# A hybrid encoder block on eight cores: the first stage's row tiles transposed by DMA instead of by TensorE

## The chip, the cores and the metric

The kernel runs on the eight cores of one Trainium2 chip. The metric is the device time of the slowest core in microseconds. A core has the engines TensorE (PE in the profile, its weight loads PEld), VectorE (DVE), ScalarE (ACT), GpSimd (POOL) and SyncE (SP, which here only issues DMAs), and 16 DMA engines that all its queues share. Each core takes half of one of the four sequences: it computes keys and values for all 4096 positions of its sequence and everything else for its own 2048 positions. The cores exchange nothing.

## The reference

```
h = RMSNorm(x)                       # x: (4, 4096, 2048) float32
z = h @ W_in                         # q-latent 512 | kv-latent 512 | rope key 64 | conv gates and input 3 x 1024
A = attention(q, k, v)               # 8 heads, unmasked, q and kv from the normed latents
B = gate_b * conv3(gate_c * sc_h)
x = x + concat(RMSNorm(A), RMSNorm(B)) @ W_o
x = x + (silu(g) * val) @ W_down     # g, val = conv3(RMSNorm(x) @ W_up)
out = RMSNorm(x)
```

The change touches how the first line's `h` becomes an operand of the second line. A matmul on TensorE sums over the partitions, so `h`, computed with one position in each partition, must be laid out with the 2048 model dimensions in the partitions before it can be multiplied by `W_in`.

## The kernel before, in words

The program is a sequence of stages: kv (`kv_plan`, `pe_kv`, `act_kv`, `dve_kv`, `sp_kv`), in-projection (`pe_in`), attention, output projection, and two passes of the feed-forward part. Only the kv stage is changed. Every engine has its own in-order program, written out from the same list of steps; semaphores tie them together.

The kv stage walks over 33 row tiles of `xall`: 32 tiles of 128 positions and one of 4. For each tile:

- SP loads 1 MB of float32 rows into one of two buffers `xt` (L1390). The load of tile i waits until tile i-2 has been normed, as that frees its buffer.
- ACT squares and sums the rows (L795) and takes the root (L797). DVE takes the reciprocal (L1006) and writes the scaled rows as bf16 into one of three buffers `hsk` (L1012), which raises `hs_done`. This group is the step "head".
- PE transposes the 16 blocks of 128 by 128 into four PSUM banks (L539), ACT copies two banks to `hT` (L819) and DVE two (L1033). This group is the step "tail".

After every four tiles there are 512 new columns in `hT`, and seven "units" follow on PE: `r` (rope keys) and 0 to 3 (the latent), each of 16 matmuls of 512 columns (L570), then `d` (L563) and `n` (the sum of squares, L558). `kv_plan` puts two units behind each tail, so in PE's program a block of transposes stands between every two units. ACT and DVE evacuate the units (L827 to L839, L1042 to L1056) between their heads. `hT` holds 2048 columns and is filled ring-wise: `ring_free` says which unit must have been read before columns are written again. The eight PSUM banks are handed out in turn (`Turns`), to transposes and units alike; `filled` and `emptied` are their semaphores.

SP also loads a table `ktb` for each four tiles (L1404), and this load waits until unit `r` of the four tiles before has been evacuated by DVE (L1056). All these loads go through one queue of SP. GpSimd loads the weights of the stage at its start (L1374) and those of the next stage once tile 9 is in (L1377).

At the end of the stage PE goes straight into `pe_in` (L585), which reads all of `hT`.

Of the kernel before, what the change touches and what calls it, by code (L numbers as in the profile page):

```python
# [17 lines left out]
NOWN = 2048  # L18

E = 2052  # L20
GROUPS = [(0, 411), (411, 411), (822, 410), (1232, 410), (1642, 410)]
NT = 17
TILES = [(128 * t, 128) for t in range(16)] + [(2048, 4)]
# [59 lines left out]
def kv_plan(turns):  # L83


    steps = [("head", 0, None), ("head", 1, None)]
    todo, pending = [], []

    def pump(n):
        for u in pending:  # L90
            steps.append(("evac",) + u)
        pending.clear()
        for _ in range(n):
            if todo:
                kb, u = todo.pop(0)
                f = turns.take(ALL)
                steps.append(("unit", (kb, u), f))
                pending.append(((kb, u), f))

    for i in range(NXT):  # L100
        if i + 2 < NXT:
            steps.append(("head", i + 2, None))
        steps.append(("tail", i, [turns.take(ALL) for _ in range(4)]))
        pump(2)

        if i % 4 == 3:
            todo.extend((i // 4, u) for u in ("r", 0, 1, 2, 3, "d", "n"))
    while todo or pending:
        pump(1)
    return steps  # L110
# [83 lines left out]
def build(book):  # L194
# [68 lines left out]
    aC2 = aC1 + 16416  # L263
    aC3 = aC2 + 8224
    aD = aC3 + 8288
    aEnd = aD + 65664
    assert aEnd <= top, (aEnd, top)


# [19 lines left out]
    place[0] = aC3  # L289
    gbc = sb("gbc", [128, D], F32)  # L290
    place[0] = aD
    hT = sb("hT", [128, KC, E], BF16)

    place[0] = aA3
    win = [sb("win%d" % i, [128, KC, 128], BF16) for i in range(3)]
# [92 lines left out]
    def signal(name, step=1):  # L388
        return Signal(nc, book, name, step)
# [4 lines left out]
    filled = [nc.alloc_semaphore("bank_filled%d" % b) for b in range(8)]  # L394
    emptied = [nc.alloc_semaphore("bank_emptied%d" % b) for b in range(8)]
    ident_in = signal("ident_in", 16)
    ctab_in = signal("ctab_in", 16)
    const_set = signal("const_set")
    twin_in = signal("twin_in", 16)
# [143 lines left out]
    def pe_kv(pe):  # L543
        pe.wait_ge(const_set.sem, const_set.at("ident_bf"))
        for what, ix, f in plan_kv:
            if what == "tail":
                pe_transposes(pe, "kv", ix, tile_rows(ix), hsk[ix % 3], f)
            elif what == "unit":
                kb, u = ix
                if u == "r":  # L550
                    pe.wait_ge(wkv_in[4].sem, wkv_in[4].at())
                    for g in kv_tails[4 * kb + 3][1::2]:
                        pe.wait_ge(emptied[g.bank], g.turn)
                pe_wait_bank(pe, f)
                if u == "n":
                    for m in range(4):
                        pe.wait_ge(sqb_done.sem, sqb_done.at(kb, m))
                        mm = pe.matmul(ps[f.bank][:, :], ones_bf[:, :], sqb[:, m, :], start=m == 0, stop=m == 3)  # L558
                elif u == "d":
                    r = kv_units[kb, "r"]  # L560
                    pe.wait_ge(emptied[r.bank], r.turn)
                    pe.wait_ge(twin_in.sem, twin_in.at())
                    mm = pe.matmul(ps[f.bank][:, :], twin[:, :], kt[:, :], start=True, stop=True)  # L563
                else:
                    if kb == 0 and u != "r":
                        pe.wait_ge(wkv_in[u].sem, wkv_in[u].at())
                    c0 = 512 if u == "r" else u * 128
                    h0 = kv_cols(kb)
                    for k in range(KC):
                        mm = pe.matmul(ps[f.bank][:, :], wkv[:, c0 // 128, k, :], hT[:, k, h0:h0 + 512],  # L570
                                       start=k == 0, stop=k == KC - 1)
                mm.then_inc(filled[f.bank], 1)

    def pe_in(pe):
        for g in kv_tails[31][1::2] + kv_tails[32][1::2]:
            pe.wait_ge(emptied[g.bank], g.turn)
        pe.wait_ge(wq4_in.sem, wq4_in.at())
        n = 0
        for what, ix, f in plan_in:
            if what == "q":  # L580
                m, g = ix
                c0, cols = GROUPS[g]
                pe_wait_bank(pe, f)
                for k in range(KC):
                    mm = pe.matmul(ps[f.bank][:, 0:cols], wq4[:, k, m * 128:(m + 1) * 128], hT[:, k, c0:c0 + cols],  # L585
                                   start=k == 0, stop=k == KC - 1)
                mm.then_inc(filled[f.bank], 1)
            elif what == "qnorm":
                g = ix
                cols = GROUPS[g][1]  # L590
                pe_wait_bank(pe, f)
                pe.wait_ge(sqq_done.sem, sqq_done.at(3, g))
                for k in range(4):
                    mm = pe.matmul(ps[f.bank][:, 0:cols], ones_bf[:, :], sqq[g % 2][:, k, 0:cols],
                                   start=k == 0, stop=k == 3)
                mm.then_inc(filled[f.bank], 1)
            else:
                wi = n % 3
                pe.wait_ge(win_in[wi].sem, win_in[wi].at(n))
                for (c0, cols), fl in zip(GROUPS, f):  # L600
                    pe_wait_bank(pe, fl)
                    for k in range(KC):
                        mm = pe.matmul(ps[fl.bank][:, 0:cols], win[wi][:, k, :], hT[:, k, c0:c0 + cols],  # L603
                                       start=k == 0, stop=k == KC - 1)
                    mm.then_inc(filled[fl.bank], 1)
                n += 1
# [199 lines left out]
    def act_kv(act):  # L806
        for what, ix, f in plan_kv:
            if what == "head":
                act.wait_ge(x_in[ix % 2].sem, x_in[ix % 2].at(ix))
                rows = tile_rows(ix)  # L810
                act_norm(act, "kv", ix, xt[ix % 2][:rows, :], rows, hsk[ix % 3], kv_tails[ix - 3][3] if ix >= 3 else None)
            elif what == "tail":
                kb, t = ix // 4, ix % 4
                if t == 0 and ring_free(kb):
                    g = ring_free(kb)
                    act.wait_ge(filled[g.bank], g.turn)
                for q in range(2):
                    act.wait_ge(filled[f[q].bank], f[q].turn)
                    act.copy(hT[:, 4 * q:4 * q + 4, tile_cols(ix)], bank_block(f[q], 0, tile_rows(ix))).then_inc(  # L819
                        emptied[f[q].bank], 1)  # L820
            elif what == "evac":
                kb, u = ix
                if u == "n":
                    act.wait_ge(filled[f.bank], f.turn)
                    if kb:
                        act.wait_ge(kv_recip.sem, kv_recip.at(kb - 1))
                    act.activation(rsb[:, :], ps[f.bank][:, :], AF.Sqrt, scale=1.0 / 512, bias=EPS).then_inc(  # L827
                        emptied[f.bank], 1)
                elif u == "d":
                    act.wait_ge(filled[f.bank], f.turn)  # L830
                    act.copy(kropeT[:, kb * 512:(kb + 1) * 512], ps[f.bank][:, :]).then_inc(emptied[f.bank], 1)
                elif u != "r":
                    act.wait_ge(filled[f.bank], f.turn)
                    if kb:
                        act.wait_ge(kv_scaled.sem, kv_scaled.at(kb - 1, u))
                        g = kv_units[kb - 1, "n"]
                        act.wait_ge(filled[g.bank], g.turn)
                    act.activation(sqb[:, u, :], ps[f.bank][:, :], AF.Square).then_inc(sqb_done.up(kb, u), 1)
                    act.copy(ckvf[:, u, :], ps[f.bank][:, :]).then_inc(emptied[f.bank], 1)  # L839
# [175 lines left out]
    def dve_kv(dve):  # L1015
# [6 lines left out]
        for what, ix, f in plan_kv:  # L1022
            if what == "head":
                rows = tile_rows(ix)
                dve_norm(dve, "kv", ix, xt[ix % 2][:rows, :], rows, hsk[ix % 3], gbc, ix)
            elif what == "tail":
                kb, t = ix // 4, ix % 4
                if t == 0 and ring_free(kb):
                    g = ring_free(kb)
                    dve.wait_ge(filled[g.bank], g.turn)  # L1030
                for q in range(2, 4):
                    dve.wait_ge(filled[f[q].bank], f[q].turn)
                    dve.tensor_copy(hT[:, 4 * q:4 * q + 4, tile_cols(ix)], bank_block(f[q], 0, tile_rows(ix))).then_inc(  # L1033
# [347 lines left out]
            pool_ffn(pool, p)  # L1381


    def sp_kv(sp):
        for what, ix, f in plan_kv:
            if what == "head":
# [8 lines left out]
                if ix == 1:  # L1395
                    sp.dma_start(out=ctab[:, :], in_=ctab_d).then_inc(ctab_in.up(), 16)
                    sp.dma_start(out=twin[:, :], in_=twin_d).then_inc(twin_in.up(), 16)
                    sp.dma_start(out=msk[:, :], in_=emask).then_inc(msk_in.up(), 16)
            elif what == "tail" and ix % 4 == 2 and ix < 32:
                kb = ix // 4  # L1400
                if kb:
                    r = kv_units[kb - 1, "r"]
                    sp.wait_ge(emptied[r.bank], r.turn)
                sp.dma_start(out=ktb[:, :], in_=ktab[kb]).then_inc(ktb_in.up(kb), 16)  # L1404
# [227 lines left out]
```

## Time and profile before

| | |
|---|---|
| time, median of 3 runs | 3693.42 us (3693.26 to 3697.13) |
| the profiled execution's own time | 3693.86 us |
| its span (slowest core, core 5) | 3692.3 us |
| spans of the eight cores | 3684.4 to 3692.3 us |
| PE busy | 3590.4 us, 97% of the span |
| ACT busy | 1384.4 us, 37% |
| DVE busy | 1261.8 us, 34% |
| POOL busy | 310.1 us, 8% |
| PE's share of the chain that ended last | 93% |
| DMA's share of that chain | 3% |

Busy time counts instructions that compute; issuing a DMA is not counted. The chain that ended last is followed back from the last instruction of the core: at each step to what released it, or to the instruction before it on its engine. An average over the span says little about one stage, so what concerns the change is read from the first 268 us, in which the kv stage runs.

### The profile page before, as it was taken

How to read it: one execution, taken by the hardware profiler on the slowest of the kernel's cores; microseconds unless marked ns; L12 is line 12 of the kernel's file. 1: busy time of each engine (PE TensorE's matmuls, PEld its weight loads, DVE VectorE, ACT ScalarE, POOL GpSimd, SP SyncE). 2: the span in 40 equal slices, each digit the busy share in tenths (PEclk: the TensorE clock that was granted, in tenths of full speed). 3: DMA queues.
4: the chain of work that ended last, by engine and by line, in shares of the span. 5: the costliest groups of instructions: out<-in, count | busy, mean ns of one | idle time of the engine just before them, and what ended most of it. 6: DMA issues, size and time to landing. Idle time of an engine off the chain costs nothing.

```text
span 3692.3 us, 64289 instructions; the slowest of 8 cores (3684.4 to 3692.3 us)
## 1 busy us (share of the span) xinstructions
PE 3590.4 (97%) x25406; PEld 2208.3 (60%) x25406; DVE 1261.8 (34%) x1610; ACT 1384.4 (37%) x2144; POOL 310.1 (8%) x248
## 2 busy tenths in 40 slices
PE   5899999999999999999999999999999999999998
PEld 2445555677777777744466666654446666665444
DVE  4663434323222222156533333320004433332003
ACT  4652000466666666722244444420114444442001
POOL 0000000000000000000012222210002222121000
PEclk9999999999999999999999999999999999999999
DMA  8423322100000000746634644357655754334644
GB/s 206 160 90 63 57 47 46 30 2 2 2 2 2 2 2 2 132 123 164 177 69 81 103 78 78 71 115 158 133 128 147 179 101 81 75 75 81 143 79 123
DMA packets 89826, 314.42 MB, mean 85 GB/s; under 512 B 39864, under 2 KB 40248, under 8 KB 62392
## 3 DMA queue, kind: packets, MB, share of 16 engines
q0 software_dynamic: 22464, 168.31, 25.9%
q1 hardware_dynamic: 67072, 142.00, 12.7%
q8 instruction: 212, 3.47, 0.4%
q14 instruction: 78, 0.64, 0.1%
HBM read 428.24 MB, written 50.34 MB: 130 GB/s over the span
## 4 chain that ended last, share of the span: by engine, by line
PE 93%; DMA 3%; DVE 2%; ACT 1%; issue 1%; DVEq 0%; SPq 0%; ACTq 0%; POOLq 0%
PE psall L745 33%; PE psall L773 16%; PE psall L603 9%; PE psall L683 7%; PE psall L660 6%; PE psall L662 6%; PE psall L719 3%; PE psall L724 3%; DMA xt<-xall 2%; PE psall L570 2%; PE psall L585 2%; PE psall L633 1%; PE psall L625 1%; PE psall L619 1%; ACT hsk L795 1%
## 5 line engine op out<-in xcount | busy, mean ns | idle before, releaser
L745 PE MATMUL psall<-h2T,wu 128*128 128x342 bf16 x8448 | 1232.5, 308 | 5.3 <-DVE h2T L1226 4.4
L745 PEld LDWEIGHTS psall<-h2T,wu 128*128 128x128 bf16 x8448 | 818.3, 97 | 419.6 <-issue 6.0
L896 ACT ACTIVATE PT<-psall 128x768 bf16<-128x768 f32 (+1 forms) x768 | 568.4, 741 | 311.2 <-PE psall L662 303.1
L773 PE MATMUL psall<-wdn,actT 128*128 128x512 bf16 x2816 | 608.1, 379 | 0.0
L773 PEld LDWEIGHTS psall<-wdn,actT 128*128 128x128 bf16 x2816 | 275.5, 98 | 332.0
L660 PE MATMUL psall<-QhN,KhT 128*128 128x384 bf16 (+1 forms) x1536 | 460.9, 309 | 1.6 <-ACT PT L896 1.4
L662 PE MATMUL psall<-QhR,kropeT 128*128 128x384 bf16 (+1 forms) x1536 | 461.2, 309 | 0.0
L1235 DVE SCALAR_TENSOR_TENSOR tg<-ug,ctab,tg 128x1024 f32<-128x1024 f32 x88 | 113.0, 1284 | 766.5 <-ACT tg L964 766.5
L683 PE MATMUL psall<-Vh,PT 128*128 128x129 bf16 x4352 | 374.0, 220 | 0.1
L683 PEld LDWEIGHTS psall<-Vh,PT 128*128 128x128 bf16 x4352 | 306.5, 98 | 83.4 <-issue 0.9
L603 PE MATMUL psall<-hT,win 128*128 128x410 bf16 (+1 forms) x1920 | 334.1, 336 | 0.0
L958 ACT COPY uv<-psall 128x342 f32<-128x342 f32 x264 | 117.5, 445 | 495.1 <-PE psall L745 495.1
L603 PEld LDWEIGHTS psall<-hT,win 128*128 128x128 bf16 x1920 | 186.0, 97 | 147.9
L1358 POOL TENSOR_TENSOR actT<-tg,tv 128x1024 bf16<-128x1024 f32 x88 | 222.0, 2523 | 546.3 <-DVE tv L1237 546.3
L660 PEld LDWEIGHTS psall<-QhN,KhT 128*128 128x128 bf16 x1536 | 149.3, 97 | 62.5 <-issue 3.8
L662 PEld LDWEIGHTS psall<-QhR,kropeT 128*128 128x128 bf16 x1536 | 150.1, 98 | 55.8 <-issue 1.0
L570 PE MATMUL psall<-hT,wkv 128*128 128x512 bf16 x640 | 150.4, 395 | 9.0 <-DVE hT L1033 8.5
L968 ACT ACTIVATE tg<-tg 128x1024 f32<-128x1024 f32 x88 | 93.1, 1058 | 149.5 <-DVE tg L1237 149.5
L958 ACT COPY ug<-psall 128x342 f32<-128x342 f32 x264 | 107.2, 440 | 85.5 <-PE psall L745 85.5
L719 PE MATMUL psall<-wo,aT 128*128 128x512 bf16 (+1 forms) x544 | 128.5, 379 | 0.3 <-issue 0.3
L724 PE MATMUL psall<-wo,ycr 128*128 128x512 bf16 (+1 forms) x544 | 128.5, 379 | 0.0
L868 ACT COPY Cf<-psall 128x410 f32<-128x410 f32 (+1 forms) x40 | 20.0, 502 | 286.1 <-PE psall L603 280.6
(144 smaller groups left out, 2574.6 us busy)
## 6 DMA issues: line engine op xcount, KB each, us to landing
wu<-w_up POOLq DMA_DIRECT2D x88, 1024.0 KB, 8.9
wdn<-w_dn POOLq DMA_DIRECT2D x32, 1408.0 KB, 13.4
xt<-xall SPq DMA_DIRECT2D x32, 1024.0 KB, 6.2
xo<-xall SPq DMA_DIRECT2D x16, 1024.0 KB, 10.7
x_kept<-xo SPq DMA_DIRECT2D x16, 1024.0 KB, 11.3
win<-w_chb POOLq DMA_DIRECT2D x24, 512.0 KB, 5.5
wo<-w_o POOLq DMA_DIRECT2D x4, 2048.0 KB, 39.9
xb<-x_kept SPq DMA_DIRECT2D x32, 256.0 KB, 6.9
```

The costliest lines, as they stand in the source:

```text
L570: mm = pe.matmul(ps[f.bank][:, :], wkv[:, c0 // 128, k, :], hT[:, k, h0:h0 + 512], start=k == 0, stop=k == KC - 1)
L603: mm = pe.matmul(ps[fl.bank][:, 0:cols], win[wi][:, k, :], hT[:, k, c0:c0 + cols], start=k == 0, stop=k == KC - 1)
L660: pe.matmul(ps[a + u][:, 0:n], KhT[hb][:, kc * 128:(kc + 1) * 128], QhN[hb][:, c0:c0 + n], start=True, stop=False)
L662: mm = pe.matmul(ps[a + u][:, 0:n], kropeT[:, kc * 128:(kc + 1) * 128], QhR[hb][:, c0:c0 + n], start=False, stop=True)
L683: mm = pe.matmul(sums_of(f, g)[:, t, :], PT[m % NPT][:, u, 128 * t:128 * t + 128], Vh[hb][:, kc, 0:129], start=kc == 0 and t == 0, stop=False)
L719: mm = pe.matmul(ps[fa.bank][:rows, :], aT[:, k, c0:c0 + rows], wo[:, fb, k, :], start=k == 0, stop=k == 7)
L724: mm = pe.matmul(ps[fb_.bank][:rows, :], ycr[oi % 2][:, k, 0:rows], wo[:, fb, 8 + k, :], start=k == 0, stop=k == 7)
L745: mm = pe.matmul(ps[fl.bank][:, 0:n], wu[wi][:, half, k, :], h2T[:, k, c0:c0 + n], start=k == 0, stop=k == KC - 1)
L773: mm = pe.matmul(ps[fl.bank][:, :], actT[:, c, t * 128:(t + 1) * 128], wdn_at(p, fb * NQ + q)[:, i, :], start=c == 0, stop=c == NUP - 1)
L896: act.activation(PT[slot][:, :, 0:n], psall[:, a:a + 2, 0:n], AF.Exp, scale=SCALE).then_inc(exp_done.up(m), 1)
L958: act.copy(ub[ui][:, c0:c0 + n], ps[fl.bank][:, 0:n]).then_inc(emptied[fl.bank], 1)
L1358: pool.tensor_tensor(actT[:, J, :], tg[:, :], tv[:, :], ALU.mult).then_inc(act_done.up(p, J), 1)
```

## The change

The 32 full tiles are transposed by one DMA each, from `hsk` straight into `hT`, issued on SP's queue. The tile of 4 positions is still transposed by PE. Rows of `hT` are 2064 columns long instead of 2052.

- `sp_transpose` waits for the normed tile, for the transposing DMA before it to have landed (so there is never more than one in flight), and every ring turn for the unit whose columns it overwrites.
- ACT's head of tile i waits for the transpose of tile i-3, which frees the `hsk` buffer, where it waited for PE's last transposes of that tile.
- PE's unit `r` waits for the fourth tile's transpose (`hT_in`) where it waited for the copies out of PSUM.
- The copies of ACT and DVE for these tiles, and their PSUM turns, are gone.

```diff
-        steps.append(("tail", i, [turns.take(ALL) for _ in range(4)]))
+        steps.append(("tail", i, [turns.take(ALL) for _ in range(4)] if i == NXT - 1 else None))
...
-    hT = sb("hT", [128, KC, E], BF16)
+    hT = sb("hT", [128, KC, EP], BF16)
...
             if what == "tail":
-                pe_transposes(pe, "kv", ix, tile_rows(ix), hsk[ix % 3], f)
+                if ix == NXT - 1:
+                    pe_transposes(pe, "kv", ix, tile_rows(ix), hsk[ix % 3], f)
...
-                    for g in kv_tails[4 * kb + 3][1::2]:
-                        pe.wait_ge(emptied[g.bank], g.turn)
+                    pe.wait_ge(hT_in.sem, hT_in.at(4 * kb + 3))
...
-                act_norm(act, "kv", ix, xt[ix % 2][:rows, :], rows, hsk[ix % 3], kv_tails[ix - 3][3] if ix >= 3 else None)
-            elif what == "tail":
-                kb, t = ix // 4, ix % 4
-                if t == 0 and ring_free(kb):
-                    g = ring_free(kb)
-                    act.wait_ge(filled[g.bank], g.turn)
+                if ix >= 3:
+                    act.wait_ge(hT_in.sem, hT_in.at(ix - 3))
+                act_norm(act, "kv", ix, xt[ix % 2][:rows, :], rows, hsk[ix % 3], None)
+            elif what == "tail" and ix == NXT - 1:
...
+    def sp_transpose(sp, i):
+
+        sp.wait_ge(hs_done.sem, hs_done.at("kv", i))
+        if i:
+            sp.wait_ge(hT_in.sem, hT_in.at(i - 1))
+        if i % 4 == 0 and ring_free(i // 4):
+            g = ring_free(i // 4)
+            sp.wait_ge(filled[g.bank], g.turn)
+        sp.dma_start_transpose(out=hT[:, :, tile_cols(i)], in_=hsk[i % 3][:, :]).then_inc(hT_in.up(i), 16)
...
-            elif what == "tail" and ix % 4 == 2 and ix < 32:
+            elif what == "tail" and ix < NXT - 1:
+                sp_transpose(sp, ix)
+                if ix % 4 != 2:
+                    continue
```

On SP, the loads of the third block of tiles stood like this before (`xt` are the two load buffers, `ktb` the table):

```order
L1390 DMA xt_73<-xall 128x2048 [waits hs_done]
L1390 DMA xt_72<-xall 128x2048 [waits hs_done]
L1390 DMA xt_73<-xall 128x2048 [waits hs_done]
L1390 DMA xt_72<-xall 128x2048 [waits hs_done]
L1404 DMA ktb<-ktab 128x512 [waits bank_emptied3]
```

The same place on SP in the changed kernel (`hsk` are the three buffers of normed rows):

```order
L1397 DMA xt_73<-xall 128x2048 [waits hs_done]
L1389 DMA_TRANSPOSE hT<-hsk_69 128x16x128 [waits hs_done,hT_in]
L1397 DMA xt_72<-xall 128x2048 [waits hs_done]
L1389 DMA_TRANSPOSE hT<-hsk_70 128x16x128 [waits hs_done,hT_in,bank_filled4]
L1397 DMA xt_73<-xall 128x2048 [waits hs_done]
L1389 DMA_TRANSPOSE hT<-hsk_68 128x16x128 [waits hs_done,hT_in]
L1397 DMA xt_72<-xall 128x2048 [waits hs_done]
L1389 DMA_TRANSPOSE hT<-hsk_69 128x16x128 [waits hs_done,hT_in]
L1414 DMA ktb<-ktab 128x512 [waits bank_emptied7]
```

Each load now has a transpose behind it that waits for the transpose before, and the next load stands behind that wait.

On PE, from the start of the program through the first block of units, before:

```order
L539 MATMUL psall<-ident_bf,hsk_68 128x128 x16
L539 MATMUL psall<-ident_bf,hsk_69 128x128 x16
L539 MATMUL psall<-ident_bf,hsk_70 128x128 x16
L539 MATMUL psall<-ident_bf,hsk_68 128x128 x16
L539 MATMUL psall<-ident_bf,hsk_69 128x128 x16
L570 MATMUL psall<-hT,wkv 128x512 x32
L539 MATMUL psall<-ident_bf,hsk_70 128x128 x16
L570 MATMUL psall<-hT,wkv 128x512 x32
L539 MATMUL psall<-ident_bf,hsk_68 128x128 x16
L570 MATMUL psall<-hT,wkv 128x512 x16
L563 MATMUL psall<-kt,twin 128x512
L539 MATMUL psall<-ident_bf,hsk_69 128x128 x16
```

In the changed kernel PE begins with the units of the first two blocks:

```order
L573 MATMUL psall<-hT,wkv 128x512 x80
L566 MATMUL psall<-kt,twin 128x512
L561 MATMUL psall<-sqb,ones_bf 128x512 x4
L573 MATMUL psall<-hT,wkv 128x512 x80
L566 MATMUL psall<-kt,twin 128x512
```

Nothing of the tiles 0 to 31 stands on PE any more; the five large units of a block follow each other.

## Rows read from the trace of the kernel before

**Rows 1.** Windows: length, busy time by engine, granted clock, DMA share, GB/s.

```profile
0.00:60.00 60.00, 15.31 (x101) 10.60 (x102) 21.41 (x28) 21.86 (x33) 2.99 (x9) 1.00 0.84 215
115.00:170.00 55.00, 49.27 (x300) 25.10 (x300) 38.38 (x45) 35.22 (x61) 0.00 (x0) 0.94 0.46 163
268.00:3692.00 3424.00, 3390.55 (x24193) 2103.26 (x24191) 1110.34 (x1431) 1240.46 (x1901) 306.62 (x238) 1.00 0.38 80
```

**Rows 2.** Waits, 0 to 250 us: total, times, longest; SP's from its own list.

```profile
ACT hsk L795 <- DMA xt<-xall: 64.5, 18, 12.5
...
PE psall L539 <- DVE hsk L1012: 37.9, 5, 15.4
...
SPq L1389 <- DVE hsk L1012: 139.3, 25, 10.4
```

**Rows 3.** Timeline of PE: start, duration; blocks of units and transposes.

```profile
15.44 1.87 PE L539 MATMUL psall<-ident_bf,hsk 128*128 128x128 bf16 x16 [15.44 <-DVE hsk L1012]
...
101.12 1.86 PE L539 MATMUL psall<-ident_bf,hsk 128*128 128x128 bf16 x16 [6.67 <-DVE kt L1056]
...
143.40 8.29 PE L570 MATMUL psall<-hT,wkv 128*128 128x512 bf16 x32 [0.17 <-issue]
...
152.42 7.07 PE L570 MATMUL psall<-hT,wkv 128*128 128x512 bf16 x32
...
223.95 8.96 PE L570 MATMUL psall<-hT,wkv 128*128 128x512 bf16 x32
...
249.49 17.43 PE L570 MATMUL psall<-hT,wkv 128*128 128x512 bf16 x80 [0.21 <-issue]
```

**Rows 4.** The chain that ended last, around two units: start, duration, what.

```profile
157.20 0.61 DVE kt L1056
158.29 6.03 DMA xt<-xall
164.46 2.01 ACT hsk L795 x2
...
232.92 0.89 PE psall L539 x16
```

**Rows 5.** Timeline of DVE: one tile's scaling.

```profile
167.12 2.35 DVE L1012 SCALAR_TENSOR_TENSOR hsk<-xt,stat,gbc 128x2048 bf16<-128x2048 f32 x1
```

**Rows 6.** DMA, 0 to 60 us: issues with size and median time to landing.

```profile
xt<-xall SPq DMA_DIRECT2D x9, 1024.0 KB, 10.8
```

**Rows 7.** DMA, 100 to 240 us: the queue's share of 16 engines; issues.

```profile
q1 hardware_dynamic: 3500, 21.34, 44.2%
...
xt<-xall SPq DMA_DIRECT2D x19, 1024.0 KB, 5.6
```

**Rows 8.** Tile hst (output stage, 512 KB, runs of 256 bytes): issues, landing.

```profile
L1455 SPq DMA_DIRECT2D h_kept<-hst x8: 519/1822/6291, 1742.9 to 1836.9; - x8
...
DMA to landing us min/median/max: 5.1/11.8/17.0
```

**Rows 9.** DMA, 1836 to 1843 us: the last of those stores, alone.

```profile
q1 hardware_dynamic: 2064, 0.52, 36.2%
```

**Rows 10.** Line 1518 (last stage, 512 KB out of SBUF, long runs): landing.

```profile
DMA to landing us min/median/max: 2.7/2.7/4.5
```

More of the change, by code:

```diff
@@ L20 @@
 E = 2052
+EP = 2064
 GROUPS = [(0, 411), (411, 411), (822, 410), (1232, 410), (1642, 410)]
@@ L265, in build @@
     aD = aC3 + 8288
-    aEnd = aD + 65664
+    aEnd = aD + 32 * EP
     assert aEnd <= top, (aEnd, top)
@@ L396, in build @@
     ident_in = signal("ident_in", 16)
+    hT_in = signal("hT_in", 16)
     ctab_in = signal("ctab_in", 16)
@@ L574, in pe_in @@
     def pe_in(pe):
-        for g in kv_tails[31][1::2] + kv_tails[32][1::2]:
+        for g in kv_tails[32][1::2]:
             pe.wait_ge(emptied[g.bank], g.turn)
@@ L1025, in dve_kv @@
                 dve_norm(dve, "kv", ix, xt[ix % 2][:rows, :], rows, hsk[ix % 3], gbc, ix)
[L1026 to L1030, printed above, removed]
+            elif what == "tail" and ix == NXT - 1:
                 for q in range(2, 4):
```

## The prediction

> **What bounds the kernel now.** I read the windows first, then the waits of the kv stage, then its chain, and last the DMA rows that resemble the new operation. From 268 us on PE is busy for 3390.6 of 3424 us [rows 1]: nothing there depends on the change, so whatever the kv stage gains or loses is carried to the end. Within the kv stage the reader is to see two stretches. Up to about 100 us the loads rule: PE is busy 15 of the first 60 us while the DMA engines are busy 84% [rows 1], and a 1 MB load takes 10.8 us to land beside the weights [rows 6]. After that PE is busy 49.3 of 55 us with the DMA engines at 46% [rows 1]; a load lands in 5.6 us [rows 7] and ACT still waits for loads, 64.5 us in 18 waits over the stage [rows 2]. So PE has little slack there, but not none, and the chain goes through both: a stretch of it runs kt, load, squares, then units and transposes [rows 4]. A block of four tiles takes (223.95 - 143.40) / 3 = 26.85 us [rows 3]. The stage's last block of units starts at 249.5 us, and that is the number that has to move [rows 3].
>
> **What is removed.** 32 x 16 transposes on PE. In the chain one tile's sixteen take 0.89 us when PE is warm [rows 4], so 32 x 0.89 = 28.5 us at most. On ACT and DVE two copies per tile each go; both engines wait for loads and for PE anyway (rows 2 for ACT), so I cost that at nothing. If the tile stream becomes late, even PE's 28.5 us are worth nothing, as PE then waits for tiles instead.
>
> **What is added.** 32 DMAs, each reading 512 KB of `hsk` and writing it to `hT` in runs of 256 bytes, each issued only when the one before has landed. This is one serial chain: tile 31 cannot be ready before (first issue) + 32 x T, T being the time from issue to landing, with all that stands ahead in the queue. Before, tile 0 was normed at 15.4 us [rows 3], and tile 31 had to be there at 249.5 us. So the point from which the new operation decides is T = (249.5 - 15.4) / 32 = 7.3 us.
>
> T itself is shown by no row. Bounds from rows: below, 2.7 us, the median landing of 512 KB out of SBUF in long runs [rows 10]. The nearest row is the output stage's store of `hst`: the same 512 KB, out of SBUF, with the same 16 runs of 256 bytes in each of 128 partitions. It lands in 5.1 us at best, in 11.8 us in the median among 1 MB loads and stores of the same queue, in 17.0 us at worst [rows 8]. The last of them ran alone, in the window of rows 9: 36.2% of 7 us, so 2.5 us of all 16 engines [rows 9]. I know no reason why transposing should be cheaper than copying such runs, but it may be much dearer, so 17.0 us is the upper end I keep.
>
> In the kv stage every transpose shares SP's queue with one 1 MB load. That load takes 44.2% of 140 us for 21.34 MB, so 61.9 / 21.34 x 1.049 = 3.05 us of the engines [rows 7]. The order on SP is load, transpose, load, transpose; a load is issued as soon as the transpose ahead of it has been issued, so the following transpose finds that load ahead of it in the queue. I take T = 5.1 + 3.05 = 8.15 us once the weights are in. For the first 10 tiles, when the weights share the engines and loads take 10.8 us, about twice the later 5.6 [rows 6, 7], I take the contested median, 11.8 us.
>
> The Trainium skill, in "DMA: Bandwidth & Descriptors", section "Latency and other measured facts", gives 261 GB/s for a DMA transpose with a non-contiguous middle dimension. That would be 2.0 us of transfer where the store of rows 9 took 2.5, and an estimate by it would be T = 7.65 us and a total some 11 us below mine; no row here shows a transposing DMA.
>
> **What is queued behind the new wait.** SP stands at transpose i until transpose i-1 has landed. Behind it are the load of tile i+3, the next transpose and, every fourth tile, `ktb`. ACT waits for the load (and for transpose i-3, which frees `hsk`), DVE for ACT, and SP again for DVE. SP already waits 139.3 us for DVE's normed tiles [rows 2]. So a late transpose delays loads too, and a loss is not made up by tiles in store: there are two load buffers and three of `hsk`.
>
> **The sum.** Tile 31 in `hT`: 15.4 + 10 x 11.8 + 22 x 8.15 = 15.4 + 118.0 + 179.3 = 312.7 us. Against 249.5 us that is +63.2. PE then comes out of a wait into the last block: where it does so now, the first 32 matmuls take 8.96 us instead of 7.07 [rows 3], so +1.9. The rest of the block, 80 matmuls and two small units, is as before. Sum +65.1 us. The profiled execution took 3693.86 us, 1.6 us outside its span and 0.4 us above the median of the runs. Forecast 3693.9 + 65.1 = 3759 us.
>
> With 8.15 us throughout, the sum is 15.4 + 260.8 = 276.2, so +28.6 us and 3722 us; with 11.8 us throughout 393.0, so +145.4 us and 3839 us. That is the likeliest case's own range.
>
> **Rivals.**
>
> Much slower, the transposing transfer itself is dear. If T is the worst landing of rows 8, 17.0 us, tile 31 comes at 15.4 + 544 = 559.4 us: +310 + 1.9 us, 4006 us. For it: `hst` shows that small runs already cost (2.5 us of the engines for 512 KB, while 1 MB in long runs costs 3.05), and a transpose has to place single elements of two bytes. Against it: 17.0 us was seen only under traffic. The Trainium skill, in "VectorE: DVE Perf Modes", section "The three transpose paths", gives 1309 ns for one 128 by 128 block by DMA. If the 16 blocks of a tile followed one another at that price, T would be 20.9 us and the estimate 4130 us; nothing in the trace shows whether they do.
>
> Faster. The transposes land within the time that a tile's load and norm take anyway, and PE's 28.5 us come out. The limit is then the loop of one load buffer, from the issue at 158.29 [rows 4] to the end of scaling at 169.47 [rows 5]: 11.2 us for two tiles, 22.4 per block against 26.85, so 4.45 x 5 = 22 us between the blocks from 115 us to 249.5. It needs T under 5.6 us with the loads still at 5.6. For it: 5.1 and 2.7 us are under that. Against it: both were seen without a load ahead in the queue, and 512 KB per tile more is put between loads. I take the middle of 0 and 28.5, 14 us: 3680 us. Place: blocks 2 to 7 on PE.
>
> No change. T is 5.1 us once the weights are in, the load ahead being hidden: 15.4 + 118 + 112.2 = 245.6 us, 3.9 us earlier than now, less 1.9 for the clock: 3692 us. It is a narrow case, between the two others.
>
> That the change does nothing can be excluded, since the order of SP's instructions shows the 32 transposes and PE's shows none.
>
> **Chances.** Forecast case 0.46; much slower 0.32; faster 0.14; no change 0.08. A difference under 0.2% (7.4 us) is one that this measurement can't tell from none. Slower by more than that is the first two, 0.78; faster 0.14; within it 0.08. The range reaches down to the faster case, 3680 us, and up to 4050 us, a little over the case of 17.0 us; what is left out is mostly a T above 18.5 us, about 0.12, and a gain over 14 us, about 0.06.
>
> **What would show it.** The transposing DMA's median time to landing after 100 us: 8.15 us if the forecast is right, over 15 in the dear case, under 5.6 in the faster one. PE's unit `r` waiting for a DMA of `hT` in each block, with the last block starting near 313 us and the blocks after 115 us being 32 to 33 us apart (4 x 8.15); in the faster case they are 22 to 25 us apart. The stage from 268 us on should keep its length of 3424 us. SP's waits should pass from DVE's normed tiles to the transposes. The granted clock should be lower in the kv stage than the 0.94 of rows 1, as PE is often idle, and full after it. The prediction is wrong if T is off, as each microsecond of T costs 32 us; if SP's time to issue a transpose is several microseconds, that counts in T and also delays the load behind it; and if transfers of other queues, the weights, are delayed by the transposes, block 0 starts later than the tiles alone say.

## The result and the profile after

The changed kernel takes 3709.5 us in the median (3705.3 to 3709.9) against 3693.9 (3693.3 to 3697.1); the ratio is 1.0038 with a 95% interval of 1.0023 to 1.0052. In some executions, of any kernel, the cores of one die or of both run at a lower granted clock and take longer; medians, ranges and ratios are those of the others. It is slower by 0.4%, in the direction of the forecast, but by about 15 us instead of 65. The profiled execution took 3709.54 us, 15.7 us more than that of before.

Where it lies is told by three windows of the changed kernel's slowest core, core 7 (columns as in [rows 1]):

```profile
0.00:60.00 60.00, 0.00 (x0) 0.00 (x0) 10.54 (x12) 10.10 (x13) 2.99 (x9) 1.00 1.01 174
115.00:170.00 55.00, 36.83 (x139) 14.76 (x137) 27.76 (x24) 28.06 (x44) 0.00 (x0) 0.78 1.03 249
285.00:3707.00 3422.00, 3390.12 (x24192) 2105.41 (x24190) 1110.42 (x1431) 1240.55 (x1900) 306.62 (x238) 1.00 0.37 80
```

From the next stage on nothing has changed: 3422 us with PE busy for 3390.1, where [rows 1] has 3424 and 3390.6. In the kv stage PE does less, its granted clock averages 0.78 against 0.94, and the 16 DMA engines, busy at 46% before, show a full share (1.03).

PE's timeline of the same core has each block of units in one piece. `x80` is the five large units of a block; compare [rows 3]:

```profile
69.81 18.90 PE L573 MATMUL psall<-hT,wkv 128*128 128x512 bf16 x80 [69.81 <-DMA hT<-hsk]
98.19 20.08 PE L573 MATMUL psall<-hT,wkv 128*128 128x512 bf16 x80
134.25 19.13 PE L573 MATMUL psall<-hT,wkv 128*128 128x512 bf16 x80
...
189.41 18.86 PE L573 MATMUL psall<-hT,wkv 128*128 128x512 bf16 x80
...
243.20 0.58 PE L561 MATMUL psall<-sqb,ones_bf 128*128 128x512 bf16 x1 [5.28 <-ACT sqb L839]
243.58 19.08 PE L573 MATMUL psall<-hT,wkv 128*128 128x512 bf16 x80
266.26 17.43 PE L573 MATMUL psall<-hT,wkv 128*128 128x512 bf16 x80 [1.40 <-DMA hT<-hsk]
```

The last block starts at 266.3 us, 16.8 us later than the 249.5 of [rows 3]. The first starts at 69.8, 15.8 us later than on the slowest core before:

```profile
54.02 8.60 PE L570 MATMUL psall<-hT,wkv 128*128 128x512 bf16 x32 [6.79 <-DVE hT L1033]
```

From the fifth to the seventh (189.41 to 243.58) the blocks are 27.1 us apart, where before it was 26.8. Between these two cores, then, nearly the whole loss is there at the first block. They are not the same core, though, and in the median of the eight cores the first block starts at 59.1 us (54.4 before), the third at 125.0 (114.6) and the last at 255.1 (244.0). The median core has lost 4.7 us at its first block and 10.4 at its third; after that only 0.7 us are added.

SP's timeline shows what made the start late (start, duration of the issue):

```profile
15.28 4.94 SPq L1389 DMA_TRANSPOSE hT<-hsk  x1
...
50.29 3.09 SPq L1389 DMA_TRANSPOSE hT<-hsk  x1
53.47 0.51 SPq L1397 DMA_DIRECT2D xt<-xall  x1
55.25 4.80 SPq L1389 DMA_TRANSPOSE hT<-hsk  x1
```

The first transpose was issued at 15.3 us and the second, which waits for it, at 50.3. In the queue shares for 16 to 50 us (packets, MB, share of the 16 engines) and the issues of that stretch, q0 carries GpSimd's weights and q1 everything of SP:

```profile
q1 hardware_dynamic: 2248, 1.77, 56.8%
q0 software_dynamic: 720, 2.62, 55.0%
...
wkv<-w_kv POOLq DMA_DIRECT2D x5, 512.0 KB, 27.9
xt<-xall SPq DMA_DIRECT2D x1, 1024.0 KB, 32.7
hT<-hsk SPq DMA_TRANSPOSE x1, 34.9
```

SP's queue took 19 us of all 16 engines and moved 1.77 MB. The two shares add up to 112%: the time of a packet includes time in which it waits beside others, so under such traffic a share is no price of a transfer. Before, in the same 34 us:

```profile
q0 software_dynamic: 720, 2.62, 48.1%
q1 hardware_dynamic: 824, 5.17, 47.7%
```

The same weights, and 5.17 MB of rows and tables beside them. A second stall of the kind, 16.6 us, is the transpose issued at 96.70, beside the next stage's weights. Over all 32 (min, median, max, in us):

```profile
L1389 SPq DMA_TRANSPOSE hT<-hsk x32: 1719/4350/14540, 15.3 to 261.1; - x32
...
DMA to landing us min/median/max: 4.3/6.7/34.9
```

The stall differs by core, and the slowest core makes the time. Cores 3 and 7 waited 36.6 and 34.9 us at most for a transpose and started their first block at 70.0 and 69.8 us; the other six waited 22 to 26 us and started at 56 to 61. The table gives when PE reaches the next stage (L585 before, L588 after), as median and last of the eight cores:

| kernel | median | last |
|---|---|---|
| before | 262.9 | 268.5 |
| changed | 274.1 | 285.3 |
| tiles 0 to 3 by PE | 263.9 | 266.7 |
| tiles 0 to 11 by PE | 260.3 | 265.4 |
| every fourth tile from 13 on by DMA | 258.8 | 263.0 |

### The profile page after: what moved, and what is told of

It is laid out like the page before. It is cut to its first block, busy times and chain, and to the rows that moved or that the text cites. A ratio compares the mean times of both kernels' runs of the same rounds, so it can differ in the third digit from the quotient of the medians.

```text
span 3707.9 us, 62930 instructions; the slowest of 8 cores (3693.7 to 3707.9 us)
## 1 busy us (share of the span) xinstructions
PE 3559.6 (96%) x24894; PEld 2177.5 (59%) x24894; DVE 1240.5 (33%) x1546; ACT 1355.2 (37%) x2080; POOL 310.1 (8%) x248
## 3 DMA queue, kind: packets, MB, share of 16 engines
q0 software_dynamic: 22464, 168.31, 25.3%
## 4 chain that ended last, share of the span: by engine, by line
PE 91%; DMA 6%; DVE 1%; issue 1%; ACT 0%; SPq 0%; DVEq 0%; ACTq 0%
PE psall L748 33%; PE psall L776 16%; PE psall L606 9%; PE psall L686 7%; PE psall L663 6%; PE psall L665 6%; DMA hT<-hsk 5%; PE psall L722 3%; PE psall L727 3%; PE psall L628 2%; PE psall L622 2%; PE psall L636 1%; PE psall L588 1%; PE psall L573 0%; PE psall L542 0%
## 5 line engine op out<-in xcount | busy, mean ns | idle before, releaser
L573 PEld LDWEIGHTS psall<-hT,wkv 128*128 128x128 bf16 x640 | 65.3, 103 | 155.4 <-issue 88.5
## 6 DMA issues: line engine op xcount, KB each, us to landing
wdn<-w_dn POOLq DMA_DIRECT2D x32, 1408.0 KB, 11.8
```

## The experiments

My theory after the result: the loss is made where transposes run beside the weight loads (A), and in the steady stretch the 16 DMA engines' time limits the stream (K). The rivals are in the expectations. The runs show A; K they only make likely, as said below.

**Tiles 0 to 11 by PE.** The edit undoes the change for the tiles that run beside weight loads:

```diff
+BY_DMA = frozenset(range(12, 32))
...
-                if ix == NXT - 1:
+                if ix not in BY_DMA:
                     pe_transposes(pe, "kv", ix, tile_rows(ix), hsk[ix % 3], f)
```

and the same choice at each place that takes, fills, empties or waits for a tile's banks.

> Tiles 0 to 11 are transposed by TensorE as before, tiles 12 to 31 by DMA as in the changed kernel. Theory A (the loss is made by the two transposes that ran beside the weight loads, which landed after 34.9 and 16.6 us): with those two gone the last block of units starts at about 251 us and the time is 3694 to 3698 us, 0 to 0.1% over the kernel before, blocks 27.3 us apart. Rival B (the transposes delay the tile stream everywhere by sharing SP's queue with the loads): at least half of the 15.7 us stays, 3702 us or more, blocks over 28 us apart.

Measured: ratio to before 1.0001 (0.9990 to 1.0011), blocks 27.3 us apart, last block at 246.4 us, 4.6 us earlier than expected. The 20 remaining transposes landed in 6.7 us in the median and 8.6 at most. Theory A holds, rival B is out: with two thirds of the tiles by DMA nothing is lost, and nothing is won.

**Tiles 0 to 3 by PE.** With `BY_DMA = frozenset(range(4, 32))` only the first stall goes.

> Tiles 0 to 3 by TensorE, 4 to 31 by transposing DMA. It takes away the first of the two stalls (the transpose that ran beside the stage's own weights) and keeps the second (tile 8 beside the next stage's weights). If both stalls make the loss, the first block of units starts at 54 us as before, one transpose of 12 us or more is left near 90 us, the last block starts at about 255 us (266.3 in the changed kernel, 246.4 with tiles 0 to 11 by TensorE), time 3698 to 3704 us. Rival: the first stall alone counts, as the stream catches up later: last block at 250 us or earlier, 3694 to 3697 us.

```profile
53.66 19.77 PE L580 MATMUL psall<-hT,wkv 128*128 128x512 bf16 x80 [13.85 <-DVE hT L1046]
...
246.04 19.11 PE L580 MATMUL psall<-hT,wkv 128*128 128x512 bf16 x80 [2.75 <-DMA hT<-hsk]
```

The last block starts at 246.0 us, and one transpose took 17.3 us, issued at 74.26. The ratio, 1.0002 (0.9958 to 1.0045), is too wide to place the time between the two expectations; the cores' tables say more. The median of the next stage's start is 263.9 us: of the 11.2 us lost in the median the first stall makes 10.2. The second shows as 3.6 us against the kernel with tiles 0 to 11 by PE. The rival, that the first alone makes the loss against before, was the better one. The first stall also costs what the changed kernel loses between its first and its third block: here the median core starts its third block at 114.0 us, before it was 114.6.

**Weights later.** GpSimd's wait before the stage's weights is moved:

```diff
-        pool.wait_ge(x_in[1].sem, x_in[1].at(1))
+        pool.wait_ge(hT_in.sem, hT_in.at(3))
```

> The changed kernel, but GpSimd issues the stage's weights only when the transpose of tile 3 has landed. Theory A (the first transpose took 34.9 us because it ran beside the weight loads): transposes 0 to 3 land in 4 to 9 us each, and tile 3 is in hT by 50 us instead of 69.8. Rival H (the first transpose is slow of itself, for instance code or tables that a first one has to fetch): transpose 0 still takes over 20 us. The first block of units may start no earlier, as it waits for the weights.

```profile
15.69 6.02 SPq L1389 DMA_TRANSPOSE hT<-hsk  x1
...
23.89 3.68 SPq L1389 DMA_TRANSPOSE hT<-hsk  x1
...
29.27 4.34 SPq L1389 DMA_TRANSPOSE hT<-hsk  x1
...
35.74 4.60 SPq L1389 DMA_TRANSPOSE hT<-hsk  x1
...
42.46 12.18 SPq L1389 DMA_TRANSPOSE hT<-hsk  x1
...
76.21 4.74 SPq L1389 DMA_TRANSPOSE hT<-hsk  x1
```

The first four now follow each other after 8.2, 5.4, 6.5 and 6.7 us; the fifth, issued at 42.46 together with the weights, takes 33.7 us. The stall went with the weights, from transpose 0 to transpose 4. Rival H is out. The block of units starts at 72.9 us, waiting for the weights, so it gains nothing. Its one time, 3734.9 us, is not compared with the others.

**Row loads cut.** Tiles from 2 on load 64 of 2048 columns.

```diff
-                sp.dma_start(out=xt[ix % 2][:rows, :], in_=xall[ix * 128:ix * 128 + rows, :]).then_inc(
+                n = D if ix < 2 else 64
+                sp.dma_start(out=xt[ix % 2][:rows, 0:n], in_=xall[ix * 128:ix * 128 + rows, 0:n]).then_inc(
```

> The changed kernel, but the loads of the tiles from 2 on bring only 64 of 2048 columns (32 KB), so that most of the row loading is left out and a transposing DMA has the queue nearly to itself. Theory F (SP's 4.35 us for issuing a transpose is the making of its descriptors, and does not depend on what else is in the queue): issue 3.5 us or more, landing 5 us or more after 100 us. Rival G (SP is held back by a full queue behind a 1 MB load): issue under 2.5 us, landing under 4.5 us.

```profile
L1389 SPq DMA_TRANSPOSE hT<-hsk x32: 1322/1932/9388, 14.7 to 208.3; - x32
...
DMA to landing us min/median/max: 4.2/4.3/17.1
...
q1 hardware_dynamic: 47288, 13.21, 48.6%
```

The last line is SP's queue from 100 to 240 us. A transpose nearly alone lands in 4.3 us, and SP issues it in 1.9 us, as rival G says: over half of the 4.35 us of issue in the changed kernel comes with the loads. That a full queue behind a load is the reason is not shown, as two runs below have the same loads and no such hold: there SP issues half a transpose in 1.2 us and a plain copy of the same bytes in 0.6. From the queue's share follows a transpose's own price: 48.6% of 140 is 68 us; less some 8 us for six tables and one 1 MB load, over 21 transposes, 2.9 us of all 16 engines. With all transposes kept, the blocks of this run come 21.5 us apart:

```profile
150.00 17.43 PE L573 MATMUL psall<-hT,wkv 128*128 128x512 bf16 x80
...
192.94 17.43 PE L573 MATMUL psall<-hT,wkv 128*128 128x512 bf16 x80
```

So the transposes hold the stream only together with the row loads.

**The same bytes, not transposed.**

```diff
-        sp.dma_start_transpose(out=hT[:, :, tile_cols(i)], in_=hsk[i % 3][:, :]).then_inc(hT_in.up(i), 16)
+        sp.dma_start(out=hT[:, :, tile_cols(i)], in_=hsk[i % 3][:, :].rearrange("p (k n) -> p k n", k=KC)).then_inc(hT_in.up(i), 16)
```

> The changed kernel with each transposing DMA replaced by a plain DMA of the same 512 KB from hsk to hT in the same runs of 256 bytes; nothing is transposed. Theory D (the price is that of moving 2048 small runs through SP's queue, transposed or not): issue 1.8 us or more, landing 6 us or more in the median, time within 5 us of the changed kernel's 3709.7. Rival E (transposing itself is what costs): issue under 1 us, landing under 5.5 us, blocks under 26 us apart, at least 10 us faster than the changed kernel.

Ratio to before 1.0012 (1.0001 to 1.0022), median 3696.8 us; issue 0.6 us, landing 5.7 us in the median and 25.7 at most; blocks 26.6 us apart. Theory D missed in all three of its signs. Of rival E's, the issue and the time came, the landing and the blocks did not: it is 12.7 us faster than the changed kernel, so transposing has its price (issue 0.6 against 4.35 us, landing 1.0 us less), but the plain copy too stalls beside the weights, on every core for 22.6 to 25.7 us, and does not bring blocks under 26 us. Most of the 12.7 us lies in the early blocks and not in the steady stretch: the median core starts its third block at 117.0 us, against 125.0 in the changed kernel. Small runs and transposing share the cost. SP's queue, from 100 to 240 us:

```profile
q1 hardware_dynamic: 48992, 34.77, 87.2%
```

The engines are not full here, and yet the blocks are only 0.5 us closer together.

**The transpose left out.** One plain block of 32 KB stands in its place, all waits kept, `hT` zeroed by DVE at the start:

```diff
+        dve.memset(hT[:, 1:16, :], 0.0)
...
+        sp.dma_start(out=hT[:, 0, tile_cols(i)], in_=hsk[i % 3][:, 0:128]).then_inc(hT_in.up(i), 16)
```

> The changed kernel with each transposing DMA replaced by a plain DMA of one 128 by 128 block (32 KB), all waits kept; hT is zeroed once at the start, so the transposes themselves are left out. It shows what the change could bring if the transposes cost nothing. Theory A: the tile stream of load and norm limits then, blocks 22 to 25 us apart, 3676 to 3686 us. Rival C (program order on ACT, which puts the squares of unit 3 behind the head of a later tile, holds PE back by itself): blocks stay 26 us or more apart, 3690 us or more.

Ratio 0.9986 (0.9975 to 0.9997), median 3689.0 us, blocks 25.3 us apart (171.82 to 222.35): above what theory A expected, below rival C. The zeroing kept DVE from the first tile until 34 us, so this run understates the gain. I repeated it with tiles 0 to 11 by PE, 12 to 15 by transposing DMA, and the block in place of the transpose from tile 16 on, zeroed by GpSimd:

> Tiles 0 to 11 by TensorE and 12 to 15 by transposing DMA; for tiles 16 to 31 the transpose is left out (one plain 32 KB block in its place), the waits kept; GpSimd zeroes the columns concerned early on. Unlike the earlier run with everything left out, nothing is late at the start. Theory A: what a free transpose would bring is small, because the tile stream (two load buffers, the norm, ACT's order) limits: blocks of tiles 16 to 31 are 25 to 26 us apart, time 3684 to 3690 us. Rival: PE was the limit, blocks 23 us apart or less, 3680 us or less.

Ratio 0.9972 (0.9937 to 1.0007), median 3681.0 us.

```profile
165.04 20.22 PE L581 MATMUL psall<-hT,wkv 128*128 128x512 bf16 x80
189.73 17.43 PE L581 MATMUL psall<-hT,wkv 128*128 128x512 bf16 x80
213.56 19.86 PE L581 MATMUL psall<-hT,wkv 128*128 128x512 bf16 x80
235.55 17.44 PE L581 MATMUL psall<-hT,wkv 128*128 128x512 bf16 x80
```

The blocks come 24.3 us apart (165.04 to 213.56), between the two expectations, and the last starts 13.9 us earlier than before. In this run PE reaches the next stage at 250.2 us in the median core, 12.7 us earlier than before. So about 12 us is what the change could bring if the transposes of the last 16 tiles cost nothing; PE still does not work through. The interval of the ratio reaches 1, so the gain is read from the cores' stage starts.

**Half the bytes.** The same kernel, but tiles 16 to 31 transpose 8 of 16 blocks:

```diff
+            sp.dma_start_transpose(out=hT[:, 0:8, tile_cols(i)], in_=hsk[i % 3][:, 0:1024]).then_inc(hT_in.up(i), 16)
```

> Tiles 0 to 11 by TensorE, 12 to 31 by transposing DMA, but tiles 16 to 31 transpose only the first 8 of 16 blocks (256 KB; the other half of the transpose is left out, its columns zeroed by GpSimd early on). Theory K (the DMA engines' time for the transposed bytes sets the tile's period): issue near 2 us, landing 4.5 to 5.2 us, blocks of tiles 16 to 31 24 to 25.5 us apart, between 27.3 of the whole and 23.5 of none. Rival M (a price per DMA, whatever its size): landing over 6 us, blocks over 26.5 us apart.

```profile
L1412 SPq DMA_TRANSPOSE hT<-hsk x16: 1231/1233/1937, 135.1 to 229.5; - x16
DMA to landing us min/median/max: 3.1/5.2/7.7
```

Blocks 25.1 us apart (164.06 to 214.17), issue 1.2 us, landing 5.2 us. Between the whole (27.3) and none (24.3), as K says, so rival M is out; the DMA engines' share from 125 to 235 us is 0.74, where it is 0.95 with the whole and 0.51 with none. The run shows that the period goes with the bytes. It does not show that full engines are the reason, since at 0.74 they are not full and the period is still 0.8 us above that of none.

**Loads on another queue.** Tiles from 12 on are loaded by GpSimd:

```diff
+        for ix in range(12, NXT):
+            rows = tile_rows(ix)
+            pool.wait_ge(hs_done.sem, hs_done.at("kv", ix - 2))
+            pool.dma_start(out=xt[ix % 2][:rows, :], in_=xall[ix * 128:ix * 128 + rows, :]).then_inc(
+                x_inp[ix % 2].up(ix), 16)
```

> The changed kernel with the row loads of the tiles from 12 on issued by GpSimd on its own queue; the transposes stay on SP. Theory K (the engines' time is what limits: a load of 3.05 us and a transpose of 3 to 3.6 us of all 16 engines for each tile): blocks stay 27 us or more apart whichever queue the loads use. Rival L (the shared queue of SP and SP's own issue time of 4.35 us limit): SP's issue falls to 2 us, landing to 5 us, blocks are 25.5 us apart or less.

```profile
q1 hardware_dynamic: 36099, 11.02, 51.3%
q0 software_dynamic: 2383, 17.29, 42.3%
...
xt<-xall POOLq DMA_DIRECT2D x16, 1024.0 KB, 7.1
...
hT<-hsk SPq DMA_TRANSPOSE x17, 7.1
```

Together the queues still use 94% of the engines. Issue 4.1 us, landing 7.1, and the blocks were 27.1 us apart at best and 32.8 in the mean from the fifth to the seventh. Nothing that rival L expected came. Why this is worse than the shared queue stays open.

**Part of the tiles by DMA.** First `BY_DMA = frozenset(range(13, 32, 2))`, measured twice:

> Tiles 13, 15, ... 31 by transposing DMA, all others by TensorE. Theory J (with all tiles by DMA the 16 DMA engines are full at about 6.8 us per tile, with none PE and the copies take their part; half and half relieves both): blocks 25.2 to 26.3 us apart, time 3686 to 3691 us, faster than before by 0.1 to 0.2%. Rival: blocks 26.8 us or more, 3693 us or more.

> The same kernel as the one with tiles 13, 15, ... 31 by DMA, measured again, as its interval was too wide. Theory J: 3686 to 3691 us, 0.1 to 0.2% faster than before. Rival: no difference, 3692 to 3696 us, since the chain of load, norm, DVE's kt and ktb on SP sets the period (26.8 us) and PE's share was not the limit.

Ratio 0.9995 (0.9961 to 1.0029) in the first; the second has only two times to compare, 3694.2 and 3697.3 us, too few for a ratio. The second's trace has the blocks 27.3 us apart (167.04 to 221.71), with the engines at 0.71. Theory J is wrong for this split: with neither the DMA engines nor PE full, the period did not fall. Which of the remaining waits holds it I did not isolate. From 130 to 240 us PE waited for ACT's squares before unit `n`, 15.6 us in four waits (9.5 before), and once, 1.65 us, for DVE's kt before a large unit; the ten transposes landed in 7.7 us.

Then one tile in four, `BY_DMA = frozenset(range(13, 32, 4))`:

> Tiles 13, 17, 21, 25 and 29 alone by transposing DMA. Theory J with a DMA queue that is less full than with every second tile: half its gain or as much, 3688 to 3692 us. Rival: no difference from before, 3692 to 3696 us.

```profile
L1405 SPq DMA_TRANSPOSE hT<-hsk x5: 5129/5349/7021, 115.0 to 219.6; - x5
DMA to landing us min/median/max: 8.5/9.1/9.6
...
141.90 14.99 PE L580 MATMUL psall<-hT,wkv 128*128 128x512 bf16 x64
...
219.88 15.24 PE L580 MATMUL psall<-hT,wkv 128*128 128x512 bf16 x64 [0.27 <-DVE hT L1046]
```

Ratio 0.9965 (0.9940 to 0.9991), median 3687.3 us; blocks 26.0 us apart over the same three steps as in [rows 3], which give 26.85. It is faster than the kernel before, and so than the changed one. Its ten times lie at 3685.8 to 3689.0 us and nine of the thirteen of before at 3690.5 to 3693.1 (the other four are 3712 to 3721 and pull the ratio down), so the gain is nearer 0.1% than 0.35%. Why this split gains and the one before did not is not isolated.

## Why the prediction was right or wrong

The forecast was 65 us slower, the measurement 15.7 by the profiled runs. The direction was right; the size was wrong by a factor of four. The three terms below that were too large, 32.3, 14.3 and 1.9 us, together 48.5, make up the difference of 48.3 us between the forecast's 65.1 and the 16.8 of the last block. By its own steps:

- **What bounds the stage, and the point of decision.** Right in the main. SP went from transpose to transpose with hardly a wait for anything else, the last block moved the time nearly one for one (16.8 us against 15.7), and the rest of the program kept its length. The point was T = 7.3 us. The median T was 6.7, on the other side of it, but with the two stalls in it the mean over the 32 was (266.0 - 15.3) / 32 = 7.8 us, and 32 times the 0.5 us above the point is the loss. So the direction came from the stalls: by the steady T alone the change would not have lost.
- **Which wait of PE carries it.** Missed. PE's unit `r` was to wait for `hT` in each block; it did so twice, before the first block and the last:

```profile
PE psall L573 <- DMA hT<-hsk: 71.2, 2, 69.8
...
PE psall L561 <- ACT sqb L839: 39.3, 11, 7.1
...
SPq L1385 <- DMA hT<-hsk: 56.3, 29, 19.2
SPq L1396 <- DVE hsk L1013: 9.6, 1, 9.6
```

  In between PE waited before unit `n` for ACT's squares of unit 3. In ACT's order these stand behind the head of a tile two further on than the next block needs, so a late tile stops PE there first.
- **T in the steady stretch, 8.15 us: the term that failed.** Measured: (266.0 - 119.0) / 22 = 6.7 us, from the transpose of tile 10 to the landing of tile 31. I added the whole landing of a lone DMA (5.1 us) and the engines' time of the load ahead of it (3.05 us). Both halves of that were too much. A lone transpose landed in 4.3 us, which is 0.8 of the error of 1.47. And 4.3 + 3.05 is still 7.35, so load and transpose overlap by some 0.7 us: of the 4.3 us of landing the engines are busy for 2.9, which leaves room for it. That they overlap is shown by the sum; that it is just this stretch in which the load runs is my reading. A sum of engine time alone, 3.05 for the load, 2.9 for the transpose and 0.2 for its share of the table, gives 6.15 us a tile, 0.5 too little. The changed kernel's own queue share gives 3.4 for the transpose:

```profile
q1 hardware_dynamic: 44050, 31.49, 94.6%
```

  94.6% of 140 us is 132.4 us; less 20 loads of 3.05 and five tables of 0.76, over 20 transposes, 3.4 us. With it the sum is 6.6 us, but that is the measured period times a share of 95% and so no test of the rule. Against engine time as the whole reason stands the plain copy, with blocks 26.6 us apart at 87%. The term was worth 22 x 1.47 = 32 us of the error.
- **The first ten tiles at 11.8 us each, 118 us: mis-sized too.** Measured 103.7 us, from 15.3 to 119.0. It is not ten slow transposes but two very slow ones, 34.9 and 16.6 us, and eight of about 6.5. The error is 14 us. That the weights would hurt was right; where and how was not foreseen, nor that the slowest of eight cores would decide (11 us in the median core, 17 in the last).
- **A transposing DMA against a copy of the same runs.** I kept the copy's 5.1 us as nearest row. Nearly alone the transpose landed in 4.3 us. As engine time it is dearer, 2.9 us, or 3.4 among the loads, against the 2.5 of [rows 9].

The Trainium skill's figure for a DMA transpose with a non-contiguous middle dimension, 261 GB/s ("DMA: Bandwidth & Descriptors", section "Latency and other measured facts"), gives an estimate of 2.0 us for 512 KB. The runs show 2.9 to 3.4, that is 155 to 180 GB/s, and here the measurement decides. The Trainium skill's 1309 ns for one block of 128 by 128 ("VectorE: DVE Perf Modes", section "The three transpose paths") do not add up over the blocks of one DMA: sixteen landed in 4.3 us, and eight in 3.1 at best.

- **The clock.** Half right. PE does lose clock by waiting, 0.78 against 0.94 in the windows: the blocks that follow a wait of 5 to 7 us before unit `n` take about 19 us. But the 1.9 us I charged the last block did not come: it took 17.43 us in both kernels, as PE had only waited 1.4 us before it.
- **SP's waits.** Right: SP's wait for DVE's normed tiles fell from 139.3 to 9.6 us, and 56.3 us for transposes took its place.
- **What is removed.** The 28.5 us "at most" took every tile at 0.89 us. [rows 3] has tiles of 1.87 and 1.86 us, and all of L539 kept PE busy for 41.5 us. The forecast gave the term no weight, so nothing came of it.
- **The rivals.** The case of 17 us each is out. The faster case was sound as a mechanism. That its 14 us lie near the 12 us of the free transposes is luck, as 14 was the middle of two bounds and the 12 are from half the tiles. It needed T under 5.6 us, and with the loads beside them whole transposes stayed at 6.7 us in the median. The no-change case supposed the load hidden behind the transpose, T = 5.1 us. It was 6.7, which makes that case 35 us too short in the steady stretch and, with its 118 us for the first ten tiles, 14 us too long before it.

## What to carry to other kernels

When two transfers alternate on one queue, do not add the whole landing of one to the engine time of the other. The sum of engine times and that sum are two bounds: 6.15 and 8.15 us here, with 6.7 measured. Before giving a busy queue a stream of small runs, look for the bulk transfers that will stand beside it: in a serial chain a single transfer that lands late costs its delay less the slack at that place. Here the first came 28 us late, and the first block of that core started 15.8 us late. A mix, with a few tiles on the new path away from the bulk loads, can win where moving all of them loses: here 0.1% against a loss of 0.4%.

## What the runs showed of the hardware

- Beside weight loads on GpSimd's queue, a DMA of 512 KB in small runs took 22 to 37 us instead of 6.7 when it transposed and 22.6 to 25.7 us as a plain copy. On the slowest core SP's 1 MB load issued just after the transpose took 32.7 us. When the weights were issued later, the stall moved with them. Why the engines move so little in that time is not shown.
- SP's time to issue a transposing DMA depends on its size and on what else is in the queue: 4.35 us for 512 KB among 1 MB loads, 1.9 with the loads cut to 32 KB, 1.2 for 256 KB among 1 MB loads. A plain copy of 512 KB in the same runs was issued in 0.6 us among the same loads.
